# One hybrid decoder layer on eight cores: wider first packets, key chunks moved up, attention transfers paced, and the end of attention reordered

## The chip, the cores and the metric

The kernel runs on all 8 cores of one Trainium2 chip. Nothing is exchanged between the cores: each computes 256 of the 2048 prompt positions and one of the eight sample streams, and reads the part of the prompt before its own positions again for itself. The time is that of the slowest core, in microseconds (us) of device time. In what follows PE is TensorE, DVE VectorE, ACT ScalarE, POOL GpSimd, and SP the engine that issues nearly every transfer.

## The reference, cut to what matters

```python
h = rmsnorm(x, g_mix); z = h @ w_in                       # split: xa, ga, q, k, v
xa_c = causal_dwconv(xa); hs = rg_lru(xa_c); ya = hs * gelu(ga)
q, k = partial_rope(q), partial_rope(k)
yb = combine_dilations([banded(q, k, v, w, d) for w, d in ((128, 1), (512, 4), (2048, 16))])
x = x + concat[ya, yb] @ w_out
h = rmsnorm(x, g_ffn)
x = x + (gelu(causal_dwconv3(h @ w_ffn_gate)) * (h @ w_ffn_up)) @ w_ffn_down
y = rmsnorm(x, g_final)
```

The model width is 1024, there are 8 heads of 64, and the feed-forward width is 3072. Three (window, dilation) patterns share one softmax. Everything is float32.

## The kernel before, in words

Every product is made of three passes of float32r matmuls: an operand is split into a high part (ACT, a copy) and a low part (DVE, a subtraction), and `product` adds hi*hi, hi*lo and lo*hi. One weight tile is 128 output channels by 1024 inputs (512 KB), that is 24 matmuls of PE.

The order on every engine is written out by hand, with semaphores; each engine runs its own list in order. SP's list is in order too, so a transfer that waits for a semaphore holds back all that stand behind it.

**Start.** The window of 2048 positions is worked off in eight chunks of 256. For chunk 0, SP loads `xh` in four pieces (two of the eight 128-row slices each, 2 KB per partition), and ACT's own queue loads `gains` and then the first weight tile `w_raw0[0]` in two halves (2 KB per partition). ACT makes `h_hi` slice by slice and `w_hi` half by half, DVE makes `h_lo` and `w_lo`; PE begins tile 0 on the first half of the slices. Behind this ACT makes two of the squares, splits tile 1 (`split_w0(1)`), and DVE makes `w_lo` of tile 1, adds the squares and makes `w_lo` of tile 2. After that, one tile is split in less time than PE needs for one.

**Before attention.** Chunk 7 is the core's own. The tiles of q (0 to 3) and of the gate branch (4 to 7) come through four raw buffers (`load_s`, `split_s`). SP also loads the keys: `kd` (near), `kf2` (dilation 4), and five chunks `kf3` (dilation 16) of 512 KB, with `vs_b` (cached values, 768 KB) and the core's values `out_v` (520 KB) between `kf2` and `kf3`. PE makes tiles 0 to 6, then `scores(0)`, then tile 7. `scores(0)` waits for all nine key transfers and for both `queries`, which DVE makes; in DVE's list `queries(1)` stands behind `split_s(6)`.

**Attention.** Eight units (every 16th position and its neighbour at distance 4) and two more for the halo rows and the sample stream, ten in all. In its step `i` PE does `scores(i + 1)`, `turn_back(i - 2)`, `weigh(i - 1)`, `turn(i)`; DVE masks, ACT takes exponentials and copies. `weigh(u)` needs the values `va`, `vb` of unit u, which SP gathers in rows of 2 KB (`load_values`, four transfers, 512 KB) as soon as `weigh(u - 3)` has freed the buffer. Behind the values of units 3, 4 and 7 SP puts one tile of the output projection (512 KB), behind those of units 5 and 6 a mask; then come the residual `x1` and the next tiles.

**End of attention.** PE fills its steps 9 and 10 with first halves (the recurrence part) of output tiles 0 and 1 (`out_half(d, 0)`), waits for `turn_back(9)`, makes `out_half(2, 0)`, then the second halves, which need all of `y_lo` (`ylo_done` at 3). DVE in its step 10 does `scale_rows(9)`, then `split_yb(2, OWN)`, then `take_yb(8)`. `turn_back(9)` waits for `scale_rows(9)` and for `take_yb(8)`.

Then the output projection, the feed-forward block and the final norm follow, PE being fed from four raw buffers throughout.

Of the kernel before, what the change touches and what calls it, by code (L numbers as in the profile page):

```python
# [91 lines left out]
def build(nc, a, o):  # L92
    with ExitStack() as ctx:
# [144 lines left out]
        w00_loaded, w00_hi, w00_lo = [sem(f"w00_loaded{i}") for i in range(2)], sem("w00_hi"), sem("w00_lo")  # L238
# [26 lines left out]
        x0_loaded = [sem(f"x0_loaded{i}") for i in range(4)]  # L265
# [79 lines left out]
        def _(e):  # L345
# [21 lines left out]
            for i in range(4):  # L367
                e.dma_start(xh[:, 2 * i:2 * i + 2], a["x_past"][0, :, 2 * i:2 * i + 2]).then_inc(x0_loaded[i], 16)
# [40 lines left out]
            def load_values(u):  # L409
# [5 lines left out]
                e.dma_start(va[u % 3][N2:], a["v_all"][bass.ds(r, n, STEP3), :]).then_inc(va_loaded[u % 3], 16)  # L415
                e.dma_start(vb[u % 3][0:N3 - n], a["v_all"][bass.ds(r + STEP3 * n, N3 - n, STEP3), :]).then_inc(vb_loaded[u % 3], 16)
# [25 lines left out]
            for i in range(N2 * STEP2 // P):  # L442
                at2 = (SEQ - C - 512) // C, i * P
                c, lo = at2[0] + at2[1] // C, at2[1] % C
                e.dma_start(kf2[:, i], a["k_all"][c, :, :, lo:lo + P]).then_inc(keys_loaded, 16)  # L445
            e.dma_start(vs_b[:], a["cache_v"][:, 4:]).then_inc(smp_loaded, 16)  # L446
# [4 lines left out]
            load_s(N_OWN - 2)  # L451
            for c in range(FAR3):
                if c == 2:
                    load_s(N_OWN - 1)
                e.dma_start(kf3[:, c], a["k_all"][c]).then_inc(keys_loaded, 16)  # L455

            e.wait_ge(roped, 2 * NC + 2)
            load_values(2)
            load_s(AT_OUT)
            for u in range(3, UNITS):  # L460
                load_values(u)
                if u in (3, 4):
                    load_s(AT_OUT + u - 2)
                if u == 5:
                    e.dma_start(msk_halo[:], a["mask_halo"]).then_inc(msk_loaded[0], 16)
                if u == 6:
                    e.dma_start(msk_smp[:], a["mask_smp"]).then_inc(msk_loaded[1], 16)
                if u == 7:
                    load_s(AT_OUT + 3)
            e.wait_ge(ya_done, 3)  # L470
            for i in range(4):
                if i == 2:
                    e.wait_ge(valued, UNITS - 1)
                    load_s(AT_OUT + RAW)
                e.dma_start(x1[:, 2 * i:2 * i + 2], a["x_own"][:, 2 * i:2 * i + 2]).then_inc(x1_loaded, 16)
            e.wait_ge(valued, UNITS)
# [19 lines left out]
        def _(e):  # L496
# [35 lines left out]
            def split_s(n):  # L532
                e.wait_ge(s_loaded[n % RAW], 16 * (n // RAW) + 16)
# [101 lines left out]
            for i in range(2):  # L635
                e.dma_start(w_raw0[0][:, khalf(i)], a["w0"][0, :, khalf(i)]).then_inc(w00_loaded[i], 16)
# [4 lines left out]
            for i in range(4):  # L641
                e.wait_ge(x0_loaded[i], 16)
                for k in (2 * i, 2 * i + 1):
                    e.activation(h_hi[0][:, k, 0:C], xh[:, k], ACT.Copy, scale=gains[:, 0, k:k + 1]).then_inc(hi0_done, 1)
                if i in (1, 3):
                    e.wait_ge(w00_loaded[i // 2], 16)
                    e.activation(w_hi[0][:, khalf(i // 2), 0:P], w_raw0[0][:, khalf(i // 2)], ACT.Copy).then_inc(w00_hi, 1)
# [204 lines left out]
        def _(e):  # L852
# [201 lines left out]
            for k in range(KD):  # L1054
# [3 lines left out]
                if k % 4 == 3:  # L1058
                    at_ = khalf(k // 4)
                    e.wait_ge(w00_hi, k // 4 + 1)  # L1060
# [121 lines left out]
            for i in range(-1, TILES + 2):  # L1182
                if i + 1 < TILES:
                    mask(i + 1, 0)
                if i + 1 < UNITS:
                    mask(i + 1, 1)
                if 0 <= i - 1 < TILES:
                    scale_rows(i - 1)
                if 0 <= i < TILES:
                    take_far(i)  # L1190
                if i == UNITS + 2:
                    split_yb(2, OWN)
                if 0 <= i - 2 < TILES:
                    take_yb(i - 2)
# [224 lines left out]
        def _(e):  # L1419
# [229 lines left out]
            def out_half(d, half):  # L1649
# [3 lines left out]
                for k in range(JT * half, JT * half + JT):  # L1653
# [5 lines left out]
            for i in range(TILES + 2):  # L1659
                if i + 1 < TILES:  # L1660
                    scores(i + 1)
                elif i <= TILES:

                    e.wait_ge(masked, sets(TILES - 2))
                    out_half(i + 1 - TILES, 0)
                if 0 <= i - 2 < TILES:
# [5 lines left out]
            e.wait_ge(masked, sets(TILES - 1))  # L1672
            out_half(2, 0)
# [185 lines left out]
```

## Time and profile before

| | |
|---|---|
| time, median of 3 runs (lowest to highest) | 643.28 us (642.66 to 645.16) |
| the profiled execution | 642.3 us |
| span of its slowest core, core 4 | 640.5 us |
| spans of all cores | 628.5 to 640.5 us |
| PE busy on core 4 | 607.8 us (95%) |
| DVE, ACT, POOL busy | 463.4, 370.8, 117.6 us |

The span goes from a core's first to its last instruction; 1.8 us of the profiled time lie outside it. The views below are of core 4 where no other core is named. "Idle before" in a row is how long the engine did nothing ahead of it, and the arrow names what ended that; "issue" means that the profile shows nothing that the engine waited for.

### The profile page before, as it was taken

The numbers are of one execution on the slowest core, as the hardware profiler recorded it, in microseconds if no ns is written. First come the engines' busy times: TensorE is split into PE (matmuls) and PEld (weight loads), VectorE is DVE, ScalarE is ACT, GpSimd is POOL, SyncE is SP. The second block draws the span as 40 slices with busy tenths as digits, with TensorE's granted clock in tenths as the row PEclk, the third lists the DMA queues.
The fourth block names the chain that finished last, engine by engine and source line by source line (L and its number), as shares of the span: only waits on it lengthen the run. The fifth ranks groups of instructions, "written<-read, shape, count | busy, mean of one in ns | idle before, by whom it ended". The sixth has DMA issues, their size and how long they took to land.

```text
span 640.5 us, 13610 instructions; the slowest of 8 cores (628.5 to 640.5 us)
## 1 busy us (share of the span) xinstructions
PE 607.8 (95%) x5601; PEld 579.0 (90%) x5601; DVE 463.4 (72%) x723; ACT 370.8 (58%) x623; POOL 117.6 (18%) x179
## 2 busy tenths in 40 slices
PE   2999999999999999999998878999999999999994
PEld 1999989898999989899996657999999999999993
DVE  4896996959598696977686764877777777764432
ACT  4777465466755547484669674775555555553430
POOL 0071010101001010101021100233334334401121
PEclk9999999999999999999998999999999999999997
DMA  8923302121220212027893653755555555566501
GB/s 225 314 49 115 96 4 84 65 84 67 79 70 1 84 68 84 0 87 210 280 322 101 185 167 134 231 171 192 171 193 173 189 172 193 171 200 190 174 28 67
DMA packets 35286, 87.88 MB, mean 137 GB/s; under 512 B 8340, under 2 KB 12820, under 8 KB 34328
## 3 DMA queue, kind: packets, MB, share of 16 engines
q1 hardware_dynamic: 34792, 86.48, 42.7%
q8 instruction: 44, 0.72, 0.5%
q10 hardware_dynamic: 432, 0.54, 0.4%
q14 instruction: 18, 0.15, 0.1%
HBM read 77.45 MB, written 9.54 MB: 136 GB/s over the span
## 4 chain that ended last, share of the span: by engine, by line
PE 89%; DMA 4%; SPq 2%; issue 2%; DVE 1%; ACT 1%; POOLq 0%; POOL 0%; DVEq 0%
PE ps L1421 28%; PE ps L1423 27%; PE ps L1422 27%; DMA kf<-keys_of_window 2%; PE ps L1513 2%; PE ps L1628 2%; DMA xh<-in_x_past 2%; PE ps L1602 1%; PE ps L1432 1%; PE ps L1636 1%; PE ps L1536 0%; SPq L445 0%; SPq L446 0%; DVE w_lo L905 0%; SPq L455 0%
## 5 line engine op out<-in xcount | busy, mean ns | idle before, releaser
L1421 PE MATMUL ps<-h_hi,w_hi 128*128 128x256 f32 (+1 forms) x512 | 146.4, 286 | 12.9 <-DVE w_lo L1061 12.7
L1421 PE MATMUL ps<-h_hi,s_hi 128*128 128x262 f32 x512 | 147.1, 287 | 0.0
L1423 PE MATMUL ps<-h_hi,s_lo 128*128 128x262 f32 x512 | 145.6, 284 | 0.0
L1422 PE MATMUL ps<-h_lo,s_hi 128*128 128x262 f32 x512 | 145.6, 284 | 0.0
L1423 PE MATMUL ps<-h_hi,w_lo 128*128 128x256 f32 (+1 forms) x512 | 145.5, 284 | 0.0
L1422 PE MATMUL ps<-h_lo,w_hi 128*128 128x256 f32 (+1 forms) x512 | 145.2, 284 | 0.0
L909 DVE TENSOR_TENSOR s_lo<-w_raw,s_hi 128x1024 fp32r<-128x1024 f32 x88 | 108.2, 1234 | 25.4 <-ACT s_hi L543 25.4
L543 ACT ACTIVATE s_hi<-w_raw 128x1024 fp32r<-128x1024 f32 x88 | 92.3, 1051 | 41.6 <-PE ps L1423 30.9
L1421 PEld LDWEIGHTS ps<-h_hi,w_hi 128*128 128x128 f32 x512 | 98.1, 192 | 13.5 <-DVE w_lo L1061 13.0
L1422 PEld LDWEIGHTS ps<-h_lo,w_hi 128*128 128x128 f32 x512 | 98.6, 192 | 0.0
L1423 PEld LDWEIGHTS ps<-h_hi,w_lo 128*128 128x128 f32 x512 | 97.9, 191 | 0.0
L1421 PEld LDWEIGHTS ps<-h_hi,s_hi 128*128 128x128 f32 x512 | 97.0, 189 | 0.8 <-issue 0.7
L1422 PEld LDWEIGHTS ps<-h_lo,s_hi 128*128 128x128 f32 x512 | 97.4, 190 | 0.0
L1423 PEld LDWEIGHTS ps<-h_hi,s_lo 128*128 128x128 f32 x512 | 97.0, 189 | 0.0
L1409 POOL TENSOR_TENSOR uc<-uc,rstd 128x262 f32<-128x262 f32 x24 | 41.8, 1742 | 86.2 <-ACT uc L800 86.2
L1421 PE MATMUL ps<-ff_hi,s_hi 128*128 128x262 f32 x192 | 54.7, 285 | 0.0
L1423 PE MATMUL ps<-ff_hi,s_lo 128*128 128x262 f32 x192 | 54.7, 285 | 0.0
L1422 PE MATMUL ps<-ff_lo,s_hi 128*128 128x262 f32 x192 | 54.6, 284 | 0.0
L1421 PE MATMUL ps<-wv_hi,h_hi 128*128 128x512 f32 x112 | 45.6, 407 | 0.0
L1422 PE MATMUL ps<-wv_lo,h_hi 128*128 128x512 f32 x112 | 44.2, 395 | 0.0
L1423 PE MATMUL ps<-wv_hi,h_lo 128*128 128x512 f32 x112 | 44.2, 394 | 0.0
L1366 POOL TENSOR_SCALAR r_<-r_ 128x1024 f32<-128x1024 f32 (+1 forms) x8 | 8.4, 1053 | 187.5 <-DVE t_ L927 187.5
(232 smaller groups left out, 1165.2 us busy)
## 6 DMA issues: line engine op xcount, KB each, us to landing
w_raw<-in_w SPq DMA_DIRECT2D x99, 512.0 KB, 4.0
xh<-in_x_past SPq DMA_DIRECT2D x6, 1024.0 KB, 5.9
keys_of_window<-rot SPq DMA_DIRECT2D x7, 512.0 KB, 3.1
values_of_window<-vst SPq DMA_DIRECT2D x14, 256.0 KB, 2.8
kf<-keys_of_window SPq DMA_DIRECT2D x5, 512.0 KB, 12.1
rope<-in_rope_past SPq DMA_DIRECT2D x7, 256.0 KB, 3.7
ks<-in_cache_k SPq DMA_DIRECT2D x4, 448.0 KB, 7.0
va<-values_of_window SPq DMA_DIRECT2D x8, 192.0 KB, 3.5
```

Source lines behind the costliest of these rows:

```text
L543: e.activation(s_hi[slot(n)][:], w_raw[n % RAW][:], ACT.Copy).then_inc(s_hi_done, 1)
L909: e.tensor_tensor(s_lo[slot(n)][:], w_raw[n % RAW][:], s_hi[slot(n)][:].bitcast(F32), ALU.subtract).then_inc(s_lo_done, 1)
L1366: e.tensor_scalar(r_[:, :, 0:n], r_[:, :, 0:n], -1.0, 1.0, ALU.mult, ALU.add).then_inc(a_done, 1)
L1409: e.tensor_tensor(uc[f % 2][:], uc[f % 2][:], rstd2[:], ALU.mult).then_inc(ucr, 1)
L1421: e.matmul(out, st_hi, mv_hi, start=first, stop=False)
L1422: e.matmul(out, st_hi, mv_lo, start=False, stop=False)
L1423: return e.matmul(out, st_lo, mv_hi, start=False, stop=last)
L1432: last = e.matmul(ps[:, b, 0:n], ones[:], ssq[:, 0:n], start=True, stop=True)
L1513: last = e.matmul(unit_banks(u, half)[32 * j:32 * j + 32, at_:at_ + n], qb[rows, j, u], keys_(rows), start=True, stop=True)
L1602: ins = e.transpose(to, pm[u % 2][half][:, P * i:P * i + P], ident[:])
L1628: last = e.matmul(ps[32 * j:32 * j + 32, 6, HD * half:HD * half + HD], pt[u % 2][:, P * to + 32 * j:P * to + 32 * j + 32], v[:, P * j + HD ...
L1636: last = e.matmul(ps[32 * j:32 * j + 32, 6, 0:P], pt[u % 2][0:n, P * to + 32 * j:P * to + 32 * j + 32], v[0:n, P * j:P * j + P], start=i = ...
```

## The change

Four things. The first x chunk comes in two pieces of 4 KB per partition, and the first weight tile in one piece of 4 KB per partition; ACT and DVE split that tile's halves earlier in their lists. The last two weight tiles before attention and the key chunks `kf3` are issued ahead of `vs_b` and `out_v`. In attention SP waits for PE's and DVE's progress between the pieces: `vb` after `turn(u - 2)`, the first half of a weight tile (or a mask) after `scores(u)`, its second half after both masks of the unit, the pieces of `x1` and the next tiles one step of PE after the other. At the end DVE does `take_yb(8)` and `split_yb(2, OWN)` ahead of `scale_rows(9)`, and PE makes the first two of four slices of `out_half(2, 0)` ahead of `turn_back(9)`.

```diff
+            def load_s_half(n, i):
+                if i == 0:
+                    e.wait_ge(s_lo_done, n - RAW + 1)
+                e.dma_start(w_raw[n % RAW][:, khalf(i)], a["w"][n, :, khalf(i)]).then_inc(s_loaded[n % RAW], 16)
...
-            for i in range(4):
-                e.dma_start(xh[:, 2 * i:2 * i + 2], a["x_past"][0, :, 2 * i:2 * i + 2]).then_inc(x0_loaded[i], 16)
+            for i in range(2):
+                e.dma_start(xh[:, khalf(i)], a["x_past"][0, :, khalf(i)]).then_inc(x0_loaded[i], 16)
...
                 e.dma_start(va[u % 3][N2:], a["v_all"][bass.ds(r, n, STEP3), :]).then_inc(va_loaded[u % 3], 16)
+                if u >= 3:
+                    e.wait_ge(turned, sets(u - 2))
                 e.dma_start(vb[u % 3][0:N3 - n], a["v_all"][bass.ds(r + STEP3 * n, N3 - n, STEP3), :]).then_inc(vb_loaded[u % 3], 16)
...
+            load_s(N_OWN - 2)
+            for c in range(FAR3):
+                if c == 2:
+                    load_s(N_OWN - 1)
+                e.dma_start(kf3[:, c], a["k_all"][c]).then_inc(keys_loaded, 16)
             e.dma_start(vs_b[:], a["cache_v"][:, 4:]).then_inc(smp_loaded, 16)
...
-            load_s(N_OWN - 2)
-            for c in range(FAR3):
-                if c == 2:
-                    load_s(N_OWN - 1)
-                e.dma_start(kf3[:, c], a["k_all"][c]).then_inc(keys_loaded, 16)
...
             for u in range(3, UNITS):
                 load_values(u)
-                if u in (3, 4):
-                    load_s(AT_OUT + u - 2)
+                e.wait_ge(scored, u + 1)
...
-                if u == 7:
-                    load_s(AT_OUT + 3)
+                else:
+                    n = {3: 1, 4: 2, 7: 3}[u]
+                    load_s_half(AT_OUT + n, 0)
+                    e.wait_ge(masked, sets(u))
+                    load_s_half(AT_OUT + n, 1)
...
-            for i in range(4):
-                if i == 2:
-                    e.wait_ge(valued, UNITS - 1)
-                    load_s(AT_OUT + RAW)
-                e.dma_start(x1[:, 2 * i:2 * i + 2], a["x_own"][:, 2 * i:2 * i + 2]).then_inc(x1_loaded, 16)
-            e.wait_ge(valued, UNITS)
+            for i in range(2):
+                e.wait_ge(turned, sets(UNITS - 2 + i))
+                e.dma_start(x1[:, 4 * i:4 * i + 2], a["x_own"][:, 4 * i:4 * i + 2]).then_inc(x1_loaded, 16)
+                e.wait_ge(valued, UNITS - 1 + i)
+                e.dma_start(x1[:, 4 * i + 2:4 * i + 4], a["x_own"][:, 4 * i + 2:4 * i + 4]).then_inc(x1_loaded, 16)
+            e.wait_ge(turned, sets(UNITS))
+            load_s(AT_OUT + RAW)
+            e.wait_ge(valued, UNITS + 1)
...
-            for i in range(2):
-                e.dma_start(w_raw0[0][:, khalf(i)], a["w0"][0, :, khalf(i)]).then_inc(w00_loaded[i], 16)
+            e.dma_start(w_raw0[0][:], a["w0"][0]).then_inc(w00_loaded, 16)
...
+                if i == TILES:
+                    take_yb(i - 2)
+                    split_yb(2, OWN)
                 if 0 <= i - 1 < TILES:
                     scale_rows(i - 1)
...
-                if i == UNITS + 2:
-                    split_yb(2, OWN)
...
+                if i == TILES + 1:
+                    e.wait_ge(masked, sets(TILES - 1))
+                    out_half(2, 0, (0, 2))
                 if 0 <= i - 2 < TILES:
                     turn_back(i - 2)
...
-            e.wait_ge(masked, sets(TILES - 1))
-            out_half(2, 0)
+            out_half(2, 0, (2, JT))
```

ACT's list at the start, before. `xh` is chunk 0, `w_raw_0` the first weight tile; the names in brackets are the semaphores that a row waits for, `x0_loaded0` to `x0_loaded3` those of the four pieces.

```order
5 L644 ACTIVATE h_hi<-xh,gains 128x256 [waits x0_loaded0,gains_loaded]
6 L644 ACTIVATE h_hi<-xh,gains 128x256
7 L644 ACTIVATE h_hi<-xh,gains 128x256 [waits x0_loaded1]
8 L644 ACTIVATE h_hi<-xh,gains 128x256
9 L647 ACTIVATE w_hi<-w_raw_0 128x4x128 [waits w00_loaded0]
10 L644 ACTIVATE h_hi<-xh,gains 128x256 [waits x0_loaded2]
11 L644 ACTIVATE h_hi<-xh,gains 128x256
12 L644 ACTIVATE h_hi<-xh,gains 128x256 [waits x0_loaded3]
```

The same place in the changed kernel:

```order
5 L654 ACTIVATE h_hi<-xh,gains 128x256 [waits x0_loaded0,gains_loaded]
6 L654 ACTIVATE h_hi<-xh,gains 128x256
7 L657 ACTIVATE w_hi<-w_raw_0 128x4x128 [waits w00_loaded]
8 L654 ACTIVATE h_hi<-xh,gains 128x256 [waits x0_loaded0]
9 L654 ACTIVATE h_hi<-xh,gains 128x256
10 L657 ACTIVATE w_hi<-w_raw_0 128x4x128 [waits w00_loaded]
11 L654 ACTIVATE h_hi<-xh,gains 128x256 [waits x0_loaded1]
```

Ahead of the first `w_hi` there now stands the landing of the whole tile, and six `h_hi` instead of four stand behind it.

SP's list from the last raw tiles to the values of unit 2, before:

```order
92 L441 DMA kd<-keys_of_window 128x4x128
93 L445 DMA kf2<-keys_of_window 128x4x128 x3
94 L446 DMA vs_b<-in_cache_v 128x1536
95 L448 DMA out_v<-vd1 128x512 [waits v_out]
96 L449 DMA out_v<-vd2 128x512
97 L450 DMA out_v<-vst0 4x512
98 L365 DMA w_raw2<-in_w 128x1024 [waits s_lo_done]
99 L455 DMA kf3<-keys_of_window 128x1024 x2
100 L365 DMA w_raw3<-in_w 128x1024 [waits s_lo_done]
101 L455 DMA kf3<-keys_of_window 128x1024 x3
```

And in the changed kernel (`w_raw2` there is tile 6, `w_raw3` tile 7):

```order
93 L452 DMA kf2<-keys_of_window 128x4x128 x3
94 L365 DMA w_raw2<-in_w 128x1024 [waits s_lo_done]
95 L457 DMA kf3<-keys_of_window 128x1024 x2
96 L365 DMA w_raw3<-in_w 128x1024 [waits s_lo_done]
97 L457 DMA kf3<-keys_of_window 128x1024 x3
98 L458 DMA vs_b<-in_cache_v 128x1536
99 L460 DMA out_v<-vd1 128x512 [waits v_out]
100 L461 DMA out_v<-vd2 128x512
101 L462 DMA out_v<-vst0 4x512
```

The two tiles and the five key chunks have moved ahead of the four other transfers.

SP's list for units 3 and 4 in attention, before (`va0`, `vb0` are the values of unit 3, `w_raw1` is output tile 1):

```order
107 L414 DMA va0<-values_of_window 96x512 [waits valued]
108 L415 DMA va0<-values_of_window 32x512
109 L416 DMA vb0<-values_of_window 48x512
110 L417 DMA vb0<-values_of_window 80x512
111 L365 DMA w_raw1<-in_w 128x1024 [waits s_lo_done]
112 L414 DMA va1<-values_of_window 96x512 [waits valued]
```

And in the changed kernel:

```order
108 L419 DMA va0<-values_of_window 96x512 [waits valued]
109 L420 DMA va0<-values_of_window 32x512
110 L423 DMA vb0<-values_of_window 48x512 [waits turned]
111 L424 DMA vb0<-values_of_window 80x512
112 L370 DMA w_raw1<-in_w 128x512 [waits s_lo_done,scored]
113 L370 DMA w_raw1<-in_w 128x512 [waits masked]
114 L419 DMA va1<-values_of_window 96x512 [waits valued]
```

Where one wait stood ahead of 1 MB, four waits now stand ahead of 256 KB each.

## Rows read from the trace of the kernel before

**Rows 1.** The cores: span and granted clock of three of them.

```profile
core 2: 638.8 us, clock 0.991
...
core 4: 640.5 us, clock 0.992
...
core 6: 628.5 us, clock 0.997
```

**Rows 2.** What PE waited for: total us, times, longest.

```profile
PE ps L1421 <- DVE w_lo L1061: 12.7, 2, 11.0
PE ps L1628 <- issue: 6.3, 3, 2.8
PE ps L1513 <- DMA kf<-keys_of_window: 2.4, 1, 2.4
PE ps L1647 <- DVE yb L1176: 1.8, 1, 1.8
```

**Rows 3.** The chain that ended last, at the start: start, us, what.

```profile
2.13 11.29 DMA xh<-in_x_past
13.44 0.91 ACT h_hi L644 x2
14.35 0.52 ACT w_hi L647
...
20.77 1.15 DVE w_lo L905
```

**Rows 4.** DMA issued at 1.64 to 1.68 us (KB, us to landing); bytes moved, 2.1 to 13.4, then 13.4 to 17.

```profile
w_raw<-in_w ACTq DMA_DIRECT2D x1, 256.0 KB, 11.1
...
DMA packets 1296, 2.68 MB, mean 237 GB/s; under 512 B 262, under 2 KB 262, under 8 KB 1296
...
DMA packets 344, 1.23 MB, mean 343 GB/s; under 512 B 43, under 2 KB 43, under 8 KB 344
```

**Rows 5.** Timeline before attention: start, us, engine, instruction, [idle before]; bytes moved, 315 to 337.

```profile
333.00 1.34 DVE L909 TENSOR_TENSOR s_lo<-w_raw,s_hi 128x1024 fp32r<-128x1024 f32 x1 [0.89 <-ACT s_hi L543]
...
337.35 1.12 DVE L1042 TENSOR_TENSOR qb<-raw,sh 128x256 f32<-128x256 f32 x2
...
340.02 1.54 PE L1513 MATMUL ps<-kd,qb 64*32 64x384 f32 x16 [2.37 <-DMA kf<-keys_of_window]
...
DMA packets 3768, 6.84 MB, mean 311 GB/s; under 512 B 245, under 2 KB 2293, under 8 KB 3765
```

**Rows 6.** Windows: us, then busy (count) of PE, PEld, DVE, ACT, POOL; PEclk, DMA share, GB/s.

```profile
340.02:343.43 3.41, 3.40 (x53) 2.15 (x54) 0.92 (x3) 3.23 (x6) 0.00 (x0) 0.50 0.80 208
...
362.38:374.99 12.61, 12.49 (x378) 9.16 (x378) 9.77 (x25) 9.29 (x20) 0.72 (x2) 1.00 0.61 173
...
405.00:500.00 95.00, 95.00 (x779) 94.90 (x778) 74.47 (x113) 56.65 (x88) 34.56 (x60) 1.00 0.61 190
```

**Rows 7.** Timeline, PE in attention, where it stopped; the second row is core 2.

```profile
362.39 0.26 PE L1628 MATMUL ps<-vd,pt 128*32 128x64 f32 x4 [2.79 <-issue]
...
357.88 0.26 PE L1628 MATMUL ps<-vd,pt 128*32 128x64 f32 x4 [1.69 <-issue]
```

**Rows 8.** DMA queues between 359.6 and 360.2 us; the tile issued at 357.61 and its landing.

```profile
q1 hardware_dynamic: 51, 0.12, 111.7%
q8 instruction: 1, 0.02, 12.5%
...
w_raw<-in_w SPq DMA_DIRECT2D x1, 512.0 KB, 7.0
```

**Rows 9.** Timeline, end of attention.

```profile
396.45 0.35 DVE L1169 TENSOR_SCALAR on<-ps,st 128x128 f32<-128x128 f32 x1 [2.85 <-PE ps L1636]
396.71 1.21 DVE L1180 TENSOR_TENSOR h_lo<-yb,h_hi 128x1024 fp32r<-128x1024 f32 x1
...
398.14 0.30 PE L1647 MATMUL ps<-ident,on 128*128 128x128 f32 x1 [1.77 <-DVE yb L1176]
...
399.00 0.18 DVE L1180 TENSOR_TENSOR h_lo<-yb,h_hi 128x24 fp32r<-128x24 f32 x1 [0.35 <-ACT h_hi L782]
```

## What the change will do, forecast before it ran

> **What bounds the kernel now.** I read four views in this order. First the cores [rows 1]: the slowest, core 4, spans 640.5 us, and core 6, which runs the same program, 628.5, so some 12 us of the time are not work but waits that fall differently on each core. Then PE's waits on core 4 [rows 2]: 12.7 us at the first tiles, 6.3 us at L1628 (`weigh`) with no releaser, 2.4 us at L1513 (`scores(0)`) for the key chunks, 1.8 us at L1647 (`turn_back(9)`). Everywhere else PE is full; the feed-forward stretch from 405 to 500 us holds 95 us of work in 95 us, 0.122 us a matmul [rows 6]. So a microsecond taken from one of these four places is a microsecond of the span, and work taken from DVE, ACT or SP anywhere else is worth nothing. The four parts of the change go to just these four. For each place I then read the timeline: what PE asked for, and when it came.
>
> **Part 1, the first packets.** The chain at the start [rows 3] runs: last piece of `xh` lands at 13.42 (11.29 us after its issue at 2.13), ACT's last two `h_hi` (0.91), the second `w_hi` half (0.52), squares, tile 1, and DVE's `w_lo` of tile 2 which ends at 21.92. From there PE is not short of weights again, so the start costs 8.5 us behind the last landing, and PE's earlier stop inside tile 0 costs nothing of its own. The change moves both ends of that chain.
> What it adds: before, the tile's halves came in step with x, the second one at 1.67 + 11.1 = 12.8, 0.6 ahead of the last x [rows 4], and only two `h_hi` and one half split (1.43 us) stood behind x. Now the tile is one transfer on a queue beside the second half of x, so I expect both to land together, and behind that landing stand two half splits and six `h_hi`: 2 x 0.52 + 3 x 0.91 = 3.77 us. That is 2.34 us more.
> What it takes away: 1.5 MB in packets twice as long may land earlier. No row shows such a load at the start. One bound: no earlier, if the packet's length does not matter. The other: from 2.1 to 13.4 us the queues moved 237 GB/s with many 2 KB packets, from 13.4 to 17 us 343 GB/s with 4 KB packets [rows 4]; if that pace held from the first packet and nothing else ran beside, 1.57 MB would take 4.6 us and land at 6.7, that is 6.7 us earlier. With the pace scaled by 237/343 the 11.29 us become 7.8, 3.5 earlier. I take 2.5, a little less than that, because the later pace may owe something to the other cores' x being done. The term is 2.34 - 2.5, **-0.2 us**; bounds +2.3 and -4.4.
>
> **Part 2, key chunks ahead.** PE stops 2.37 us until `scores(0)` starts at 340.02, ended by the last `kf3` [rows 5]. From 340.02 to 343.43 PE then has a granted clock of 0.50 [rows 6], the lower of its two levels, which costs 3.41 x 0.5 = 1.7 us. Before the stop PE had been full. After the change `vs_b` and `out_v`, 1.3 MB, are behind the keys; at the 311 GB/s of that stretch [rows 5] that is 4.2 us, so the last key lands near 335.8 instead of 340.0, 2 us before PE asks (337.65). What is late next is DVE: `queries(1)` ends at 337.35 + 1.12 = 338.47 [rows 5], which alone would leave a stop of 0.8. But it is late because DVE waits 0.89 us for the split of tile 6 at 333.00 [rows 5], and that tile's transfer also passes the 1.3 MB; without that wait `queries(1)` ends at 337.6, as PE asks. SP holds the third to fifth `kf3` behind tile 7's buffer, which gets free when DVE has split tile 3; by then 1 MB and more is still queued, so the DMA engines do not run dry. `vs_b` is wanted by the last unit only, `out_v` by nobody soon. The term: 2.3 of the stop and 1.7 of the clock, **-4.0 us**; bounds -1.6 (a stop of 0.8 stays and the clock falls again) and -4.1.
>
> **Part 3, pacing.** PE's stops in `weigh` are in the middle of a row of like matmuls, with no wait in the program: 2.79 us before the row at 362.39, on core 2 1.69 us before the same four matmuls [rows 7]. From the end of that stop to the next lie 378 matmuls [rows 6], three times 126, that is with weight loads and waits some 256 instructions each. A queue of its own, "instruction", has one packet of 0.02 MB between 359.6 and 360.2, while PE stands, and SP's queue is full beside it [rows 8]. So I read the stops as PE running out of instructions, because the fetch of the next block was held up by transfers issued just before: unit 4's values and a tile, 1 MB in a row, the tile 7.0 us to its landing [rows 8]. Now the same 1 MB comes in four pieces over a unit of 4.2 us (12.61 / 3, [rows 6]), that is 250 GB/s against the 311 the queue moved before, so a piece is mostly gone when the next comes, and no fetch finds more than one or two pieces (about 1 to 2 us) ahead of it.
> Cost of the waits: behind each waiting piece on SP stand the values of the next unit. `va` is asked for at the same step as before, `vb` one `turn` later, still two units (8.4 us) before `weigh`, against the 7.0 us to the landing of the tile [rows 8]. Output tiles 1 to 3 come one step later than before and are split two steps after that; tiles 4 to 6 have until PE's fourth output tile. Those are covered; without that cover each us of lateness would be one of PE's.
> The term has bounds 0 (fetches wait as before) and -6.3 (none stops PE). I take **-5.0**, leaving 1.3, since a unit with 250 GB/s asked of it is not idle.
> The Trainium skill says (DMA: Bandwidth & Descriptors, Queues, rings and completion order) that a DMA engine takes turns between its queues packet by packet. By that rule a fetch waits for one packet whatever SP has queued, and this term is 0, a rival below. The fetch of rows 8 that ran only after PE had stopped speaks against it.
>
> **Part 4, the end of attention.** PE stops 1.77 us before `turn_back(9)` at 398.14 [rows 9]. It waits for DVE, which does `scale_rows(9)` (396.45), `split_yb` (1.21) and `take_yb(8)` in this order, after having stood idle for 2.85 us [rows 9]. The latter two now fill that idle time, so `turn_back(9)` is free at about 396.85. PE meanwhile makes six matmuls of `out_half(2, 0)`, 6 x 0.122 = 0.73, and transposes at 397.1, 1.0 us earlier. `ylo_done` comes 399.00 + 0.18 - 398.14 = 1.04 after the transpose, and the six matmuls that are left cover 0.9 of it. So the second halves start at 398.2 instead of 399.9 (398.34 plus 12 matmuls): **-1.6 us**. Bounds: 0, if `y_hi` came too late for DVE's idle time (PE's and ACT's lists ahead of it are unchanged, so I see no reason), and -1.8.
>
> **The sum.** -0.2 - 4.0 - 5.0 - 1.6 = -10.8 us on core 4, against its own execution's 642.3: 631.5. The median of the runs shown is 643.28, 1.0 above that execution, by which it would be 632.5. The other cores lose the same kinds of wait, the best ones less, so they draw together at about 626 to 630 of span. I say **632 us**, 1.8% faster. Bounds alone: from 642.3 + 2.3 - 1.6 = 643.0 to 642.3 - 4.4 - 4.1 - 6.3 - 1.8 = 625.7.
>
> **The rivals.**
> 1. Pacing does not help the fetches. For it: they need not have been held up by SP's queue, only by a busy memory, and the bytes per unit stay. Against it: the stop of rows 7 came where SP had just issued 1 MB. Time: 642.3 - 5.8 = 636.5.
> 2. Packet length does nothing at the start, and the longer list behind the tile's landing is all that is left: +2.3 instead of -0.2, so 634.0. For it: the same bytes, on the same queues, at the same time. The Trainium skill puts the size from which transfers run at line rate at 512 B (DMA: Bandwidth & Descriptors, Specifications), by which this rival holds; the step from 237 to 343 GB/s in rows 4 does not bear that out by itself, as more than the packets changed.
> 3. Slower: the values come late. SP now stands still in four places a unit, and a late piece delays all behind it. If a `vb` takes over 8.4 us from its release to its landing, `weigh` waits for it, in five units. At 11.0 us, each loses 2.6, together 13: 642.3 - 5.8 + 13 = 649.5. It decides from about 9.6 us on (5 x 1.2 = 6). Against it: 7.0 us was the worst seen, with 1 MB in one go.
>
> **Chances.** My forecast 0.62 (627 to 635), rival 1 0.15, rival 2 0.13, rival 3 0.05, something below 627 or a smaller loss I do not see 0.05. The range that takes in the first three is 627 to 639. A change of 0.5%, 3.2 us, is about what can be told from none here; all but rival 3 and the worst mixtures clear it: faster 0.88, within it 0.07, slower 0.05.
>
> **What would show it.** Right: no stop over 0.3 us before `scores(0)` and a granted clock of 1.00 after it; stops without a releaser in `weigh` of 1 to 2 us in total on the slowest core; at `turn_back(9)` a stop under 0.3 us, and perhaps 0.1 before the second halves; at the start, the tile and the second half of x landing within 0.5 us of each other, and DVE's `w_lo` of tile 2 ending 10.8 us behind that. Wrong: if the whole tile lands well after x, the start loses what part 4 gains; if fetches still stop PE for 5 us, the reading of part 3 fails.

## The result: 0.7% faster, less than half of the forecast

The changed kernel takes 639.47 us (median) against 643.45, a ratio of 0.9926 (95% interval 0.9905 to 0.9948): 4.0 us faster. Measured again later it was 639.28, ratio 0.9935 (0.9915 to 0.9955). Forecast were 632.0 us and 627 to 639. Runs in which cores had a lower granted clock take some per cent longer (one of the seven of the changed kernel, 59 of 79 of the kernel before in the later measurements) and are left out of the ratios, the table and what follows.

First the cores of the changed kernel, with span and granted clock. Before, they lay 12 us apart [rows 1]; now 7. The best core has become slower, the worst faster; the mean of the eight spans fell by only 0.8 us, from 635.6 to 634.8.

```profile
core 2: 637.1 us, clock 0.996
...
core 4: 638.5 us, clock 0.996
...
core 7: 631.7 us, clock 0.994
```

What PE waited for on core 4 (total us, times, longest), against [rows 2]:

```profile
PE ps L1432 <- DVE w_lo L1071: 13.1, 1, 13.1
PE ps L1639 <- issue: 5.7, 5, 1.5
PE ps L1432 <- DVE h_lo L1239: 2.5, 2, 1.7
PE ps L1432 <- DVE w_lo L915: 0.6, 1, 0.6
...
PE ps L1524 <- DMA kf<-keys_of_window: 0.4, 1, 0.4
```

The wait for `kf` has shrunk from 2.4 to 0.4, the one at `turn_back(9)` is gone. The start is no shorter, the stops in `weigh` (now L1639) are 5.7 in five instead of 6.3 in three, and 2.5 us before the feed-forward block are new.

At the start, DMA issues of 1.15 to 1.3 us with their us to landing, then ACT, DVE and PE (start, us, what, [idle before]):

```profile
w_raw<-in_w ACTq DMA_DIRECT2D x1, 512.0 KB, 10.5
xh<-in_x_past SPq DMA_DIRECT2D x1, 512.0 KB, 9.9
```

```profile
11.71 0.63 ACT L657 ACTIVATE w_hi<-w_raw 128x512 fp32r<-128x512 f32 x1 [5.86 <-DMA w_raw<-in_w]
...
13.12 0.58 PE L1432 MATMUL ps<-h_hi,w_hi 128*128 128x256 f32 x1 [13.12 <-DVE w_lo L1071]
...
22.36 0.38 PE L1432 MATMUL ps<-h_hi,w_hi 128*128 128x256 f32 x1 [0.59 <-DVE w_lo L915]
```

The tile lands at 11.68, 0.57 behind the second half of x (11.11); until then ACT is idle for 5.86 us, and PE, which before began at 11.04 on the first half, begins at 13.12. The `w_lo` of tile 2 that PE waits for comes 10.7 us behind the landing, as forecast (10.8).

The stops in attention, PE on core 4:

```profile
353.74 0.22 PE L1639 MATMUL ps<-va,pt 128*32 128x64 f32 x1 [1.09 <-issue]
...
358.71 0.26 PE L1639 MATMUL ps<-vd,pt 128*32 128x64 f32 x4 [0.78 <-issue]
...
363.94 0.47 PE L1639 MATMUL ps<-vd,pt 128*32 128x64 f32 x18 [1.04 <-issue]
...
369.59 0.22 PE L1639 MATMUL ps<-va,pt 128*32 128x64 f32 x1 [1.48 <-issue]
...
378.96 0.36 PE L1639 MATMUL ps<-vd,pt 128*32 128x64 f32 x10 [1.28 <-issue]
```

On core 4 before, the other two stops besides that of [rows 7] were:

```profile
375.82 0.26 PE L1628 MATMUL ps<-vd,pt 128*32 128x64 f32 x3 [0.83 <-issue]
...
382.64 0.36 PE L1628 MATMUL ps<-vd,pt 128*32 128x64 f32 x10 [2.65 <-issue]
```

Where before stood 2.79, 0.83 and 2.65, there is now about 1 us in nearly every unit. From the new start of `scores(0)` on (338.45; window: us, busy and count of PE, PEld, DVE, ACT, POOL, clock, DMA, GB/s) the clock is no longer 0.50 [rows 6]:

```profile
338.45:343.43 4.98, 4.98 (x88) 4.12 (x96) 2.53 (x5) 4.77 (x9) 0.72 (x2) 1.00 0.73 216
```

And the new stop, with SP's queue ahead of it and one piece of the chain that ended last:

```profile
396.88 0.43 SPq L490 DMA_DIRECT2D out_lru_h<-h_out  x1
397.36 0.64 SPq L491 DMA_DIRECT2D out_k<-kd  x1
398.03 1.67 SPq L492 DMA_DIRECT2D out_k_smp<-ks_new  x1
399.75 17.38 SPq L365 DMA_DIRECT2D w_raw<-in_w  x7
```

```profile
400.25 10.44 DMA w_raw<-in_w
```

```profile
417.71 0.39 PE L1432 MATMUL ps<-h_hi,s_hi 128*128 128x262 f32 x1 [1.70 <-DVE h_lo L1239]
...
419.13 0.39 PE L1432 MATMUL ps<-h_hi,s_hi 128*128 128x262 f32 x1 [0.79 <-DVE h_lo L1239]
```

A buffer that DVE freed at 397.9 is asked for again at 399.75, behind three stores; the next tile takes 10.44 us, and `h_lo` stands behind its split.

One core is a matter of chance, so the next table has means over the eight cores of each profiled execution: "start" is what PE stood in the first 25 us (25 less its busy time), "attention" the sum of its gaps over 0.14 us from `scores(0)` to the last `turn_back` (0.43 of it a wait for DVE that all kernels have), "FF" those from there to 500 us. The time is the median (number of runs). "Mean core" is the mean of the eight spans over these runs, which one slow core does not move; of the kernel before, first row, it is that of the one execution above. The kernel before was timed again beside the later runs, on the second, third and fourth chip of the experiments.

| kernel | time, us | mean core | start | attention | FF |
|---|---|---|---|---|---|
| before | 643.5 (7) | 635.6 | 11.3 | 4.1 | 0.0 |
| before, on chips 2, 3, 4 | 642.5 (6); 642.9 (8); 641.6 (6) | 635.7; 636.5; 636.0 | | | |
| changed; again (changed_2) | 639.3 (6); 639.3 (12) | 634.7; 634.6 | 13.2; 13.5 | 5.0; 4.5 | 0.5; 0.5 |
| keys_end | 639.0 (5) | 633.9 | 11.6 | 5.5 | 0.2 |
| no_start; again (old_start_2) | 636.5 (4); 636.5 (7) | 632.4; 632.3 | 10.9; 11.0 | 4.0; 3.8 | 0.1; 0.3 |
| no_pace | 640.3 (4) | 635.0 | 13.3 | 4.6 | 0.2 |
| pace_only | 643.5 (5) | 636.2 | 11.4 | 4.3 | 0.0 |
| x_4k | 636.1 (4) | 632.0 | 11.8 | 4.2 | 0.1 |
| tile_whole | 636.5 (5) | 632.1 | 12.1 | 4.5 | 0.1 |
| old_lists | 637.5 (9) | 633.8 | 13.0 | 4.1 | 0.5 |
| phase | 638.7 (8) | 634.0 | 11.2 | 5.7 | 0.4 |
| early | 639.2 (7) | 634.2 | 11.4 | 5.2 | 0.5 |
| quiet_att (work left out) | 635.2 (1) | 630.2 | 11.5 | 3.0 | 0.1 |
| tiles_only (work left out) | 631.9 (1) | 627.8 | 11.2 | 1.1 | 0.2 |
| tiles_first | 636.7 (8) | 632.5 | 11.0 | 4.5 | 0.1 |
| spread | 634.3 (6) | 629.6 | 11.2 | 2.7 | 0.4 |
| spread_late | 632.4 (6) | 628.9 | 11.4 | 2.2 | 0.0 |

The stops come from one profiled execution of each kernel, and cores differ (in attention 1.8 to 6.7 us before, 4.0 to 6.9 changed), so a difference of a few tenths between two means of stops tells nothing.

### The profile page after: what moved, and what is told of

The parts are those of the page before. It is cut to its first block, busy times and chain, and to the rows that moved or that the text cites. A ratio compares the mean times of both kernels' runs of the same rounds, so it can differ in the third digit from the quotient of the medians.

```text
span 638.5 us, 13616 instructions; the slowest of 8 cores (631.7 to 638.5 us)
## 1 busy us (share of the span) xinstructions
PE 606.9 (95%) x5601; PEld 578.0 (91%) x5601; DVE 463.8 (73%) x723; ACT 371.6 (58%) x623; POOL 117.6 (18%) x179
## 4 chain that ended last, share of the span: by engine, by line
PE 40%; DMA 4%; issue 2%; DVE 2%; SPq 1%; ACT 1%; POOLq 0%; POOL 0%; DVEq 0%; ACTq 0%
PE ps L1432 11%; PE ps L1434 11%; PE ps L1433 11%; DMA kf<-keys_of_window 2%; PE ps L1639 2%; PE ps L1524 2%; DMA w_raw<-in_w 2%; PE ps L1613 1%; SPq L365 1%; DVE s_lo L919 1%; PE ps L1647 1%; PE ps L1547 0%; DVE h_lo L1239 0%; SPq L457 0%; PE ps L1658 0%
```

## The experiments

Where a diff is against "old start", that is no_start. The first four kernels ran on one chip; phase, x_4k, tile_whole, old_start_2, spread and spread_late on a second; early, old_lists, changed_2 and pace_only on a third; the other two on a fourth.

**keys_end**: the kernel before with only parts 2 and 4 of the change (their hunks of the diff).

> Parts 2 and 4 alone (key chunks ahead, end of attention reordered), start and pacing as before. My theory: the start part and the pacing gave nothing or lost, so this kernel keeps the whole gain: against before -4.0 (keys: stop 2.0, clock 1.7) and -1.7 (end), 637.5 us, 1 to 3 us below the changed kernel; at the start w_lo of tile 1 ends at 14.4 to 18.1 us as before, stops in weigh 1.4 to 6.3 us by core as before. Rival: start and pacing do gain on the slowest core, then this kernel is slower than the changed one, 641 or more. For the new stop ahead of the feed-forward block (2.5 us on core 4): if pacing, by issuing output tiles later, makes it, it is absent here (under 0.3 on all cores); if it comes from attention ending earlier while the tiles' stream stays, it is here too.

639.0 us, 0.5 below the changed kernel and not the theory's 1 to 3, but not the rival's 641 either: the start is the old one, yet the stops in attention are 5.5 (before 4.1), which I had not expected. With 3.5 to 7.7 from core to core that may be chance, and its cause stays open (`vs_b`, now behind the keys, is no part of it: on core 0 it lands at 335.5, before `scores(0)` begins). The new stop is here too, 0.5 on three cores, so it does not take the pacing to make it.

**no_start**: the changed kernel with part 1 undone.

> The changed kernel with the start as before (x in four pieces of 2 KB, first tile in halves, old lists of ACT and DVE). My theory: the one-piece tile lands with or behind the second x half, so PE's first matmul came at 11.4 to 13.1 us instead of 8.9 to 11.0; undone, it comes at 9 to 11 again, w_lo of tile 1 ends at 14.4 to 18.1, and the time falls by 1 to 2.5 us to 637 to 638.5. Rival: only the core whose x lands last counts, and there the start lost 0.4; then 639 to 639.5, no change that can be told.

636.5 us, 2.8 below the changed kernel, and PE stands 10.9 us instead of 13.2. The two ran on different chips, but the mean core, which differs by at most 0.9 between chips in the kernel before, is 2.3 lower, and all of this came out the same on another chip (old_start_2). The theory held, a little past its 1 to 2.5 us: the new start is a loss.

**no_pace**: the changed kernel with part 3 undone.

> The changed kernel with the attention transfers as before (no waits for PE's progress). My theory: pacing does not shorten the stops, it spreads them (one of about 1 us in nearly every unit instead of two or three of 2 to 3), so here they are again 1.4 to 6.3 us by core, mean 3.5 against 4.5 with pacing, and the time is 638.5 to 640, the same within 1 us. Rival: pacing saved what I forecast and another loss hid it; then this kernel is 4 to 5 us slower than the changed one, 644.

640.3 us, stops 4.6 where the theory had 3.5. No loss of 4 to 5 us, so pacing had not brought that; it is worth about 1 us here, and 2.5 between keys_end and no_start, which differ by it alone (mean core: 0.3 and 1.5). Each of these kernels has four to six runs that lie 2 to 4 us apart, so only the order of size can be read from this.

**quiet_att**: keys_end with

```
-            load_s(AT_OUT)
-            for u in range(3, UNITS):
-                load_values(u)
-                ...
+            for n in range(RAW):
+                load_s(AT_OUT + n)
+            ... both masks
...
-                    e.wait_ge(va_loaded[u % 3], 32 * (u // 3 + 1))
+                    e.wait_ge(va_loaded[u % 3], 32)
```

> Parts 2 and 4 alone, and attention without traffic: the values of units 3 to 7 are not gathered (those of units 0 to 2 are used again), the four output tiles and the masks are asked for at the start of attention, so from about unit 2 to unit 7 nothing is moved but PE's own instructions. Theory that transfers hold the fetches up: the stops in weigh without a releaser vanish from the units without traffic, under 0.3 us each, under 1 us in all on every core. Rival, the fetch of 256 instructions takes longer than PE needs for its last block by itself: a stop of 0.5 to 1 us stays in most units, 2 to 5 us in all on every core, as with traffic.

Windows of 356 to 385 us for PE alone (us, busy, count, clock, DMA share, GB/s), core 4; all eight cores have 29.00 busy of 29.00:

```profile
356.00:385.00 29.00, 29.00 (x868) 1.00 0.30 89
```

The same window of the changed kernel, core 4:

```profile
356.00:385.00 29.00, 24.42 (x788) 1.00 0.73 170
```

Without traffic no fetch stops PE: transfers are the cause, and the rival, a stop in most units without them, is out. But the burst of 2.6 MB ahead of it cost each core 1.8 to 4.0 us in `turn(0)` and the first `weigh`; on core 4:

```profile
PE ps L1600 <- issue: 1.9, 1, 1.9
PE ps L1626 <- issue: 1.7, 1, 1.7
```

**phase**: old start, and a unit's transfers in one go.

```
                 if u >= 3:
                     e.wait_ge(valued, u - 2)
+                    e.wait_ge(turned, sets(u - 2))
...
+                load_s_half(AT_OUT + (u - 1) // 2, (u - 1) % 2)
```

> The changed kernel with the start as before and the attention transfers in another phase: all that a unit asks for (its values, half an output tile or a piece of x1, 512 to 768 KB) is issued in one go behind turn(u - 2), that is right after PE has fetched its next block, and nothing ahead of a fetch. My theory: without traffic a fetch ends 1.8 us after PE enters a block and PE can go on 1.2 us later, against the 3.9 us that a block of attention lasts, so a fetch has only 0.9 us to spare; a transfer costs when it lies between the entry and the fetch, not by its bytes. Here the bytes of a unit are gone (768 KB at 311 GB/s, 2.5 us) before the next entry: the stops in attention fall from a mean of 4.0 us a core to under 2.5, and the time to 634 to 635.5, 1 to 2 us below the same kernel with the pacing. Rival: only the bytes in a unit count; then the stops keep their mean of 4 us and the time its 636 to 638.

Wrong, and worse than the rival had it: 5.7 us of stops and 638.7, 2.2 above the old start on the same chip. Core 4 shows why. PE goes on at 358.47 in a new block; SP's list just before (start, us), and PE's next stop:

```profile
355.38 0.30 SPq L420 DMA_DIRECT2D va<-values_of_window  x1
...
358.07 0.43 SPq L370 DMA_DIRECT2D w_raw<-in_w  x1
358.54 0.43 SPq L471 DMA_DIRECT2D msk_halo<-in_mask_halo  x1
```

```profile
358.47 0.47 PE L1635 MATMUL ps<-vd,pt 128*32 128x64 f32 x18 [0.77 <-issue]
364.68 0.22 PE L1635 MATMUL ps<-va,pt 128*32 128x64 f32 x1 [2.02 <-issue]
```

The queues from 358.47 to 362.3 (packets, MB, share), and those from 362.3 to 363.4:

```profile
q1 hardware_dynamic: 407, 0.77, 74.0%
```

```profile
q1 hardware_dynamic: 118, 0.21, 76.7%
q8 instruction: 1, 0.02, 5.5%
```

The unit's transfers take 3.2 us to issue and land up to 6.8 us behind the first issue, past the entry. The instruction queue has nothing until 362.3, and PE stands 2.02 us.

**x_4k** (old start, x in two pieces of 4 KB) and **tile_whole** (old start, first tile in one piece), with **old_start_2** to compare:

> The changed kernel with the first tile in halves and the lists of ACT and DVE as before, but x in two pieces of 4 KB. My theory: the length of the packet does nothing for the landing, and what the start lost is the tile that comes whole. Then the last x lands at 9.8 to 12 us as with 2 KB, PE stands 10.5 to 11.5 us in all until 25 us (mean of cores 10.9 with the old start, 13.2 with the new), and the time is that of the old start within 1 us, 636 to 638. Rival: 4 KB packets of x hold up the tile's halves beside them; then PE stands 12.5 us or more here too.

> The changed kernel with x in four pieces of 2 KB and the lists of ACT and DVE as before, but the first tile in one piece of 4 KB. My theory: the tile then lands behind the last x or beside it, at 10 to 12 us, PE can't begin until then, and stands 12.5 to 14 us in all until 25 us, as with the whole new start; the time is 2 to 3 us above that of the old start, 638.5 to 640. Rival: it was the order of the lists, in which six h_hi and not four stand behind the tile's landing; then PE stands 11 to 12 us.

> The changed kernel with the start as before once more, on the chip of the three others, to compare them with: 636 to 638 us, PE standing 10.9 us in all until 25 us, and 4.0 us in attention (means of cores).

Both theories missed in part. Either wide transfer alone costs PE 0.8 to 1.1 us at the start and the time nothing (636.1 and 636.5 against 636.5). With tile_whole x comes in time for the first half, and the tile lands at 9.2 to 10.4 us; with both it lands at 9.9 to 11.9 and meets the longer list. In x_4k the last of x lands at 9.1 us instead of 11.1 (means of cores; 0.9 of it by an earlier issue), against the theory, and the tile's second half at 12.4 instead of 10.5, as the rival had it, though PE stood less than the rival's 12.5. SP asks for the next tiles 0.9 us earlier there too, and no run separates that from the length of the packets.

**early**: phase without its added line, so behind `weigh(u - 3)`; the last half tile and the pieces of `x1` go behind a `weigh` too.

> As the kernel that issued a unit's transfers behind turn(u - 2), but behind weigh(u - 3), 1.2 us earlier; same bytes, same order, start as before. There the stops in attention grew to a mean of 5.7 us, against 3.9 with the pacing, since SP took 3.2 us to issue a unit's transfers and they landed up to 6.8 us behind the first issue, past PE's next entry into a block; and the fetch of that block ran when the transfers issued before the entry had landed (entry 358.47, last tile issued 358.07 and landed 362.22, fetch 362.34). My theory: a fetch stands in line behind all that was issued before PE entered the block. Then 1.2 us earlier is worth about 1.2 us in each of the 4 units that stopped: mean of the stops 2 to 4 us, time 635 to 637, 2 to 3 us below the same with turn. Rival: a fetch is slow as long as anything moves; then the moment makes no difference, the mean stays over 5 us and the time at 638 to 639.

639.2 us and 5.2: the moment hardly matters, my picture of a line in which the fetch stands fell in its size, and the rival held.

**old_lists**: the changed kernel with ACT's and DVE's lists at the start as before; **changed_2** the changed kernel again.

> The changed kernel with ACT's and DVE's lists at the start as before (first half of the tile behind four h_hi, second behind eight), both wide transfers kept. Each wide transfer alone cost PE 0.8 to 1.1 us at the start (mean of cores 11.8 and 12.05 against 11.0), both with the new lists 2.2 (13.2). My theory: the two costs add up, 1.9 of the 2.2, and the new lists, with two h_hi more behind the tile's landing (2 x 0.45 us), make the rest: PE stands 12.3 to 13 us in all until 25 us, time within 1 us of the changed kernel, 0 to 1 below. Rival: the lists make half of it or more; then PE stands under 12.2 us and the time is 2 us or more below the changed kernel.

> The changed kernel once more, on the chip of the three others: 638.5 to 640 us, PE standing 13.2 us in all until 25 us and about 5 us in attention (means of cores); 2 to 3 us above what the same kernel with the old start took (636.5).

637.5 against 639.3 on the same chip; PE stands 13.0 against 13.5. The lists make 0.5 of the 2.2 us of standing, as the theory had it, but 1.8 in time, more than it had and nearly the rival's. The mean core gains 0.8, which is nearer to the 0.5; the rest is the slowest core's, and why it gains more the runs do not show.

**pace_only**: the kernel before with part 3 alone.

> The kernel before with the pacing alone. My forecast had -5.0 us for it. My theory now: it moves the stops from two or three large ones to a small one in nearly every unit; the mean over the cores stays at 3.5 to 4.5 us (before: 4.1), but the cores come out more alike, and the time, which is that of the worst core, falls by 0 to 2 us: 641 to 643. Rival: pacing is worth what was forecast and something else in the whole change ate it; then 637 to 639.

643.5 us, ratio 0.9993 (0.9954 to 1.0032), stops 4.3 against 4.1. Alone, the pacing is worth nothing that can be measured.

**tiles_first** and **tiles_only**: old start with

```
             load_values(2)
-            for i in range(2):
-                load_s_half(AT_OUT, i)
+            for n in range(RAW):
+                for i in range(2):
+                    load_s_half(AT_OUT + n, i)
+            ... both masks
             for u in range(3, UNITS):
                 load_values(u)
-                ...
```

and, for tiles_only, the pacing kept but no `load_values(u)` and the waits of quiet_att.

> The changed kernel with the start as before, and the four output tiles and both masks asked for at the start of attention; later only the values, 512 KB a unit instead of up to 1 MB, with the waits of the pacing. In all traces so far a fetch whose entry found nothing issued and not yet landed ran 1.0 us behind the entry and cost nothing; with transfers still 2 to 3 us from landing 1.5 us behind and 0.2 of a stop, at 3 to 4 us 2.0 and 0.6, over 5 us 3.4 and 1.9. My theory: what is in flight at the entry sets the stop, and half the bytes give far less than half of it: from 16 us behind scores(0) on, stops of 0.5 to 1.5 us a core (mean), against 3.4 with the tiles among the values; the burst ahead of that costs 2 to 3 us as in the run without traffic; time 635.5 to 637.5, the same. Rival: any transfer holds a fetch up; then the values alone stop PE for 2.5 to 3.5 us there, and with the burst the time is 638 to 640.

> The changed kernel with the start as before and without the gathers of the values of units 3 to 7 (those of units 0 to 2 are used again); tiles, masks and x1 come as with the pacing. My theory: a half tile of 256 KB has landed before the next entry or just behind it, so from 16 us behind scores(0) on PE stops under 1 us a core (mean). Rival, any transfer: 2 us or more.

With the values alone, PE is full from 357 us on in six cores of eight; core 3 loses most:

```profile
357.00:385.00 28.00, 27.14 (x824) 1.00 0.44 120
```

So half the bytes give next to no stop, but the burst gives it back (up to 3.6 us at one entry), and the time stays at 636.7. The stops from 16 us behind `scores(0)` on are 2.5 us, past the theory's 0.5 to 1.5 and where the rival began, because those of the burst reach into that stretch; behind 357 us the rival does not hold. Tiles alone: 0.7 us from 16 us behind `scores(0)` on. Either kind of transfer by itself nearly fits beside the fetches; both together don't.

**spread** and **spread_late**: old start, and

```
+            e.wait_ge(turned, sets(0))
+            ... output tile 1
+            e.wait_ge(valued, 1)
+            ... output tile 2
             for u in range(3, UNITS):
                 load_values(u)            # behind valued u - 1 instead of u - 2, in one go
...
+            e.wait_ge(valued, UNITS - 1)
+            ... output tile 3, then x1
```

spread_late has the three stores behind the third feed-forward tile in SP's list.

> The changed kernel with the start as before and at most 512 KB asked for in a unit: output tile 0 ahead of scores(1) as now, tile 1 behind turn(0), tile 2 behind weigh(0), then the values of unit u (512 KB, one go) behind weigh(u - 2), one unit later than now and still two steps of PE (8 us) ahead of weigh(u), tile 3 behind weigh(6), x1 piece by piece behind that. The bytes of the whole attention are the same. My theory (in flight at the entry): the stops in attention fall from a mean of 3.9 us a core to 1 to 2, of which 0.43 is a wait for DVE that every kernel has, and the time from 636.5 to 633.5 to 635. Rival (the total of the bytes counts): 3.5 us or more again, 636 to 637.

> As spread, and the stores of lru_h, k and k_smp (about 530 KB, which hold SP for 2 to 3 us) stand three weight tiles later in SP's queue. If they make the new stop at the first feed-forward tile (PE waits for h_lo of the second norm, 0.1 to 0.6 us as a mean of cores, 2.5 on the worst), it is under 0.1 us as a mean here and the time 0.2 to 0.6 below spread. If it comes from attention ending earlier against the same stream of tiles, it is 0.2 to 0.6 as there.

634.3 and 632.4 us, against 636.5 for the old start on the same chip. The stops in attention are 2.7 and 2.2 us, more than the 1 to 2 of the theory and less than the rival's 3.5. What PE of core 4 still waits for in spread, of `weigh` and at the feed-forward block:

```profile
PE ps L1639 <- issue: 1.8, 1, 1.8
PE ps L1432 <- DVE h_lo L1239: 0.7, 1, 0.7
```

Nearly all stops that are left lie between 358 and 370 us, where the masks of 320 KB each, which I had counted as small, come on top of the values; that the masks make these stops is not shown by a run of its own. In spread_late the second row is gone on all cores (PE busy for 30.00 us of 395 to 425), so the stores were the cause of the new stop. The time fell by 1.9 us where 0.2 to 0.6 had been expected; the mean core fell by 0.7, so most of the 1.9 is the slowest core's. This kernel is the fastest of all that compute the whole result, 1.6% below the kernel before on the same chip (632.4 against 642.5 us, an earlier measurement). Its cores:

```profile
core 3: 626.2 us, clock 0.995
...
core 5: 630.5 us, clock 0.996
```

**All traces together.** PE's stops without a releaser come 256 instructions apart (or a multiple; matmuls, weight loads and waits counted), so the entries into a block can be counted out. For the 1041 entries between 346 and 380 us of all 18 traces (eight cores each) I took how long after the entry the last transfer issued before it was still to land, how long after the entry the fetch began, and the stop at the block's end:

| still to land | entries | fetch begins after | mean stop |
|---|---|---|---|
| under 0.3 us | 62 | 0.9 us | 0.00 |
| 0.3 to 1 us | 97 | 1.1 us | 0.01 |
| 1 to 2 us | 168 | 1.2 us | 0.02 |
| 2 to 3 us | 295 | 1.5 us | 0.19 |
| 3 to 4 us | 215 | 2.0 us | 0.62 |
| 4 to 5 us | 106 | 2.7 us | 1.09 |
| over 5 us | 98 | 3.5 us | 1.88 |

A fetch itself takes 1.1 us, and where PE had stopped it went on 1.4 us after its end. With 0.9 to begin, that is 3.4 of the 3.9 us that a block of attention lasts: a fetch has half a microsecond to a microsecond to spare. The table by itself shows only that the two go together; that less in flight makes the stops smaller is what quiet_att, tiles_only and spread show.

## Why the prediction was wrong, point by point

**Pacing, -5.0, is the step that failed.** Its term measured 5.7 left of 6.3 on core 4 (-0.6), and nothing when the pacing stood alone; 1 to 2.5 us in company of the other parts is the most that any pair of kernels shows for it. That transfers hold the fetches up was right, as quiet_att shows. Wrong was "a piece is mostly gone when the next comes, and no fetch finds more than one or two pieces (about 1 to 2 us) ahead of it": landing takes 2.5 to 6.5 us from the issue, longer than a quarter of a unit, so pieces overlap, and what an entry finds still to land has nearly the same mean, 3.1 and 3.2 us, before and after. And a fetch can spare under 1 us, so that a stop spread over all entries costs as much as three big ones. Rival 1 held.

**The start, -0.2, was mis-sized.** The longer chain behind the landing was right (10.7 us against 10.8 forecast). The landing was not: core 4 gained 1.7 us, but it was the worst of eight; as a mean the last landing went from 11.3 to 11.0, 0.3 instead of 2.5 earlier. So rival 2 held, its +2.3 being +2.0 to 2.3 (13.2 and 13.5 against 11.3). The step from 237 to 343 GB/s did not carry over to the start when the packets got longer. By the Trainium skill (DMA: Bandwidth & Descriptors, Specifications) both lengths lie above the size for line rate; the last landings, 11.3 and 11.0, agree. What x_4k adds is that one of the two loads can land earlier at the cost of the other.

**Keys, -4.0, held on core 4.** The stop fell from 2.37 to 0.40 and the clock stays at 1.00, which is 3.7 us with the forecast's 1.7 for the clock. Over the cores the stop fell from 1.7 to 0.3, and only cores 0, 4 and 7 had been at the lower clock there (mean 0.86, 0.93 and 0.93 from 330 to 355 us, now 1.00 on all), some 0.9 us as a mean: 2.3 us, then, and not 4.0. Not foreseen: the stops in attention of keys_end, 5.5, beside which the pacing is worth 2.5 us (no_start) and alone nothing.

**The end, -1.6, held**: the 1.77 us before `turn_back(9)` are gone on every core.

**Not in the sum: the stop before the feed-forward block**, 2.5 us on core 4, 0.5 as a mean. PE came there earlier, the tiles did not, since three stores stand ahead of them. I had called the later tiles covered, and put this at nothing.

With rivals 1 and 2 both true the sum is 642.3 + 2.3 - 4.0 - 1.6 = 639.0, and 639.3 to 639.5 was measured. That this is so near is luck in part, since the sum is of core 4 and leaves out the new stop. The means of the profiled cores do close: +2.0 at the start, -2.3 at the keys, +0.9 in attention, -1.8 at the end and +0.5 before the feed-forward block make -0.7, and the mean span fell by 0.8. I had given each rival a chance of its own and none to both together, which is why the range ends at 639.

**Why rival 1 held.** The fetch begins the later the more is still to land, 0.9 to 3.5 us behind the entry, and a block of attention leaves it no such time; a block of the projections, 126 matmuls of 0.122 us, lasts 15 us and shows no stop [rows 6]. The rule of the Trainium skill that I weighed (DMA: Bandwidth & Descriptors, Queues, rings and completion order), turns packet by packet, gave a term of 0, which is about what came; the reason that I took from it, that a fetch waits for one packet whatever SP has queued, is not borne out by the 0.9 to 3.5 us. By the Trainium skill (Runtime: NRT & Kernel Launch, Instruction fetch mechanics) instructions come in blocks of 256, which the distance of the stops confirms. In the same section the Trainium skill has the crossing of a block's border mostly hidden, which holds here for blocks of 15 us and not for those of 3.9.

## What to carry to other kernels

A short block of small matmuls leaves an instruction fetch little time, so keep the bytes in flight at each entry low (512 KB a unit here) rather than slicing the same bytes finer. Let a kernel begin on the smallest pieces it can use: a whole tile that lands with the last input puts off all that stands behind it (2.3 us here together with x in two pieces; either alone cost PE about 1 us and the time nothing that shows). And when a stop is removed, look at what the earlier arrival meets next: here it was three stores, whose move took 1.9 us off the time and 0.7 off the mean core.

## What the runs showed of the hardware that was not expected

A fetch of 16 KB begins 0.9 us after the entry with idle queues and 3.5 us after it when more than 5 us of transfers are still to land. Transfers of 64 to 320 KB mostly took some 2.5 to 6.5 us from issue to landing in attention, with pacing and without. Whether the fetch stands in one line with the transfers on a DMA engine or shares something else with them stays open: phase and early differ by 1.2 us in the moment of issue and hardly in the stops (5.7 and 5.2), which a plain line would not give.
